# Two-block transformer step on one core: the first weights loaded between the tiles of x, and the first projection begun with the first turned tile

### What does this kernel compute?

```python
def first_block(x, ...):
    h = rms_norm(x, norm_gain)              # 512 x 1024
    z = h @ w_in                            # q 512, six kv parts of 128, gates, ...
    # k_cmp, v_cmp: 32-token blocks, stride 16, + position embedding, MLP
    kc = rms_norm(silu(flat @ w1 + b1) @ w2, k_norm_gain[0])
    # three attention branches share bias = rel_bias[t5_bucket(dist)]
    ...
def second_block(x, c, ...):
    mod = c @ w_ada + b_ada                 # its first parts are summed early
    ...
```

### What does the change do?

The first projection's weights (kv) are no longer loaded after all of x but after its tiles 0 and 1, in two halves with a semaphore each. TensorE turns the tiles 0 and 1, projects tile 0 (pe_kv, new), turns the tiles 2 and 3, and only then makes the line and the turned columns; the other kv tiles follow. The products kw of the tiles 1 to 3, which stood between the ada parts, now stand behind the turned blocks, and the bias behind them; the q tiles alternate with the ada parts 0 to 3. ScalarE computes a root of a constant first, and takes its evictions in the new order; VectorE computes the scalars before it fills the blocks for the compression.

```diff
--- before.py
+++ after.py
@@ -419,6 +419,7 @@
     stage_in = sig(*[f"stage{i}_in" for i in range(4)], step=16)
     xg_in = sig(*[f"xg{i}_in" for i in range(4)], step=16)
     yo_out = sig(*[f"yo{i}_out" for i in range(2)], step=16)
+    kv_late_in = sig("kv_second_half_in", step=16)
     ones_set, norm_act, norm_dve = sig("ones_set", "norm_act", "norm_dve")
     hn_act, hn_dve, conv_dve, cmp_act, cmp_dve = sig("hn_act", "hn_dve", "conv_dve", "cmp_act", "cmp_dve")
     spl_act, spl_dve, rope_act, rope_dve = sig("spl_act", "spl_dve", "rope_act", "rope_dve")
@@ -441,7 +442,12 @@
 
 
     def sp_x(sp, ws):
-        for i in range(NT):
+        for i in range(2):
+            sp.dma_start(xs[:, i, :], A["x"][0, tile(i), :]).then_inc(*x_in[i].up())
+        w = wv(0, 8, 512)
+        sp.dma_start(w[:, 0:4], wsrc(w1in, 512, 512)[:, 0:4]).then_inc(*ring[0].up("kv"))
+        sp.dma_start(w[:, 4:8], wsrc(w1in, 512, 512)[:, 4:8]).then_inc(*kv_late_in.up())
+        for i in range(2, NT):
             sp.dma_start(xs[:, i, :], A["x"][0, tile(i), :]).then_inc(*x_in[i].up())
         sp.dma_start(MISC[:, 0:256], CD[:, CSMALL + 2048:CSMALL + 2304]).then_inc(*more_in.up())
         sp.dma_start(K[:, 129:CSMALL], CD[:, 129:CSMALL]).then_inc(*more_in.up())
@@ -495,12 +501,25 @@
         wp.wait_ge(*gain_in.at())
         wp.wait_ge(*consts_in.at())
         pe.transpose(u.ap[:, 0:8], NG[0:8, :], ident[0:8, 0:8]).then_inc(*u.filled)
-        pe_line(pe, wp, (0, 1))
         pe_xT(pe, wp, 0)
         pe_xT(pe, wp, 1)
-        pe_line(pe, wp, (2, 3))
+        pe_kv(pe, wp, (0,))
         pe_xT(pe, wp, 2)
         pe_xT(pe, wp, 3)
+        pe_line(pe, wp, range(4))
+        pe_cols(pe, wp)
+
+    def pe_kv(pe, wp, tiles):
+        w = wv(0, 8, 512)
+        for i in tiles:
+            u = B.take(0, 8, "kv", i)
+            wp.wait_ge(*u.free)
+            for c in range(8):
+                if c % 4 == 0:
+                    wp.wait_ge(*(kv_late_in.at() if c else ring[0].at("kv")))
+                    wp.wait_ge(*B.use("xT", i, c // 4).out)
+                t = pe.matmul(u.ap, hT[:, c, tile(i)], w[:, c, :], start=c == 0, stop=c == 7)
+            t.then_inc(*u.filled)
 
     def pe_xT(pe, wp, i):
         for q in range(2):
@@ -519,6 +538,8 @@
             for c4 in range(4):
                 t = act.activation(hT[:, 4 + c4, tile(i)], u.ap[:, tile(c4)], ACT.Identity, scale=NGC[:, 4 + c4:5 + c4])
             t.then_inc(*u.read)
+        wa.wait_ge(*ones_set.at("root"))
+        act.activation(HS[:, 1:2], HS[:, 0:1], ACT.Sqrt)
         for i in range(NT):
             wa.wait_ge(*x_in[i].at())
             act.activation(xn1[:, i, :], xs[:, i, :], ACT.Square, accum_out=SS[:, i:i + 1]).then_inc(*norm_act.up("sum", i))
@@ -530,6 +551,7 @@
         turned(3)
 
     def dve_norm(dve, wd):
+        dve.memset(HS[:, 0:1], 1.0).then_inc(*ones_set.up("root"))
         dve.memset(REL[32:33, :], 1.0).then_inc(*ones_set.up())
         u = B.use("gain")
         wd.wait_ge(*u.full)
@@ -548,10 +570,8 @@
             dve.tensor_scalar(xn1[:, i, :], xs[:, i, :], RS[:, i:i + 1], None, ALU.mult).then_inc(*norm_dve.up("xn", i))
             if i:
                 turned(i - 1)
-            if i == 1:
-                dve_line(dve, wd, (0, 1))
         turned(3)
-        dve_line(dve, wd, (2, 3))
+        dve_line(dve, wd, range(4))
 
     def wait_hT(w, i):
         w.wait_ge(*B.use("xT", i, 0).out)
@@ -626,7 +646,6 @@
 
 
     def sp_kvq(sp, ws):
-        sp.dma_start(wv(0, 8, 512), wsrc(w1in, 512, 512)).then_inc(*ring[0].up("kv"))
         sp.dma_start(wv(3, 8, 280)[:, :, 0:256], wsrc(w1in, 1024, 256)).then_inc(*ring[3].up("kw"))
         sp.dma_start(wv(3, 8, 280)[:, :, 256:280], wsrc(w1in, 1792, 24)).then_inc(*ring[3].up("kw"))
         sp.dma_start(wv(1, 8, 512), wsrc(w1in, 0, 512)).then_inc(*ring[1].up("q"))
@@ -642,12 +661,11 @@
                 t = pe.matmul(u.ap[:, 0:nw], hT[:, c, tile(i)], wv(slot, 8, nw)[:, c, :], start=c == 0, stop=c == 7)
             t.then_inc(*u.filled)
 
-    def act_kv(act, wa):
-        for i in range(NT):
+    def act_kv(act, wa, tiles):
+        for i in tiles:
             u = B.use("kv", i)
             wa.wait_ge(*u.full)
             act.activation(KVD[:, i], fv(u.ap, [[64, 4], [0, 2], [1, 64]]), ACT.Copy)
-            wa.wait_ge(*B.use("xT", 3, 0).out)
             act.activation(KV[:, i, 0:256], u.ap[:, 256:512], ACT.Copy).then_inc(*u.read)
 
     def act_q(act, wa):
@@ -3200,17 +3218,14 @@
     def tensor_program(pe):
         wp = Waits(pe)
         pe_norm(pe, wp)
-        pe_tokens(pe, wp, "kv", 0, 512)
+        pe_kv(pe, wp, (1, 2, 3))
         pe_tokens(pe, wp, "kw", 3, 280, (0,))
-        pe_cols(pe, wp)
         pe_blocks(pe, wp)
+        pe_tokens(pe, wp, "kw", 3, 280, (1, 2, 3))
         pe_bias(pe, wp)
-        pe_tokens(pe, wp, "q", 1, 512, (0, 1, 2))
-        pe_ada(pe, wp, 0)
-        pe_tokens(pe, wp, "q", 1, 512, (3,))
-        for i in (1, 2, 3):
+        for i in range(NT):
+            pe_tokens(pe, wp, "q", 1, 512, (i,))
             pe_ada(pe, wp, i)
-            pe_tokens(pe, wp, "kw", 3, 280, (i,))
         pe_ada(pe, wp, 4)
         pe_hidden(pe, wp)
         pe_ada(pe, wp, 5)
@@ -3243,12 +3258,12 @@
         wa = Waits(act)
         act_loads(act, wa)
         act_norm(act, wa)
-        act_kv(act, wa)
-        act_kw(act, wa, (0,))
+        act_kv(act, wa, (0,))
+        act_scalars(act, wa)
+        act_kv(act, wa, (1, 2, 3))
+        act_kw(act, wa, range(NT))
         act_bias(act, wa)
-        act_scalars(act, wa)
         act_q(act, wa)
-        act_kw(act, wa, (1, 2, 3))
         act_headnorm(act, wa)
         act_hidden(act, wa)
         act_u(act, wa, (0,))
@@ -3277,9 +3292,9 @@
         wd = Waits(dve)
         dve_norm(dve, wd)
         dve_cols(dve, wd)
-        dve_st(dve, wd)
         dve_scalars(dve, wd)
         dve_clear(dve, wd)
+        dve_st(dve, wd)
         for p in range(7):
             dve_ada(dve, wd, p, 0, 8)
             if p > 1:
```

### What does the profiler show before the change?

The page is one execution under the profiler, slowest core; times in us unless marked ns, Lnnn a source line. Parts: engine busy times, 40 slices in busy tenths (PEclk is TensorE's granted clock), DMA queues, the critical chain, the costliest instruction groups (busy, mean ns, idle before and its releaser), DMA issues.

```text
span 1295.9 us, 13572 instructions
## 1 busy us (share of the span) xinstructions
PE 1222.4 (94%) x5056; PEld 693.1 (53%) x5056; DVE 559.9 (43%) x1432; ACT 307.7 (24%) x725; POOL 249.4 (19%) x221
## 2 busy tenths in 40 slices
PE   6999999999999999999999989999999999988885
PEld 3555444455544444488884445866674564433342
DVE  2177384376645421217982367522222543222221
ACT  4222634433310000224022245400100221111110
POOL 6100012255520000071510030302300121211100
PEclk9999999999998999999998999999999999998998
DMA  9858104224253204223122011302239499999995
GB/s 331 182 169 229 65 1 130 81 83 144 68 194 119 94 0 147 102 77 125 70 93 102 12 55 38 96 3 65 66 117 395 154 348 400 409 400 407 412 401 187
DMA packets 94935, 212.85 MB, mean 164 GB/s; under 512 B 20109, under 2 KB 54301, under 8 KB 83047
## 3 DMA queue, kind: packets, MB, share of 16 engines
q1 hardware_dynamic: 81344, 190.51, 39.8%
q0 software_dynamic: 10320, 18.80, 5.8%
q10 hardware_dynamic: 3200, 2.61, 0.6%
HBM read 205.20 MB, written 14.75 MB: 170 GB/s over the span
## 4 chain that ended last, share of the span: by engine, by line
PE 75%; SPq 10%; DVE 6%; DMA 4%; ACT 3%; issue 2%; ACTq 0%; POOL 0%; POOLq 0%; DVEq 0%
SPq L2855 8%; PE PS L2317 7%; PE PS L1016 6%; PE PS L642 5%; PE PS L1445 4%; PE PS L2380 4%; PE PS L1525 4%; PE PS L1708 4%; PE PS L1710 4%; PE PS L2488 3%; PE PS L2987 3%; PE PS L1454 2%; DMA AN<-in_w_down 2%; PE PS L1754 2%; PE PS L1766 2%; PE PS L714 2%
## 5 line engine op out<-in xcount | busy, mean ns | idle before, releaser
L1016 PE MATMUL PS<-HT,W 128*128 128x512 f32 x256 | 124.7, 610 | 1.8 <-ACT AN L1180 1.7
L1279 POOL TENSOR_SCALAR AN<-AN,SM 128x128 f32<-128x128 f32 (+3 forms) x64 | 72.4, 1138 | 200.6 <-DVE SM L1382 200.6
L1313 DVE SCALAR_TENSOR_TENSOR AN<-AN,COLA 128x256 f32<-128x256 f32 x168 | 86.0, 512 | 5.6 <-DMA AN<-in_w_ada 0.6
L642 PE MATMUL PS<-W,HT 128*128 128x512 f32 (+1 forms) x192 | 72.0, 533 | 0.0
L2987 PE MATMUL PS<-AN,HT 128*64 128x512 f32 x192 | 61.5, 632 | 10.6 <-DMA X<-in_w_up 6.4
L1016 PEld LDWEIGHTS PS<-HT,W 128*128 128x128 f32 x256 | 44.5, 193 | 38.9 <-issue 35.3
L3072 DVE TENSOR_TENSOR HT<-HT,PS 128x256 f32<-128x256 f32 x16 | 6.7, 421 | 131.5 <-ACT HT L3047 131.5
L2488 PE MATMUL PS<-W,AN 128*128 128x512 f32 x128 | 57.6, 597 | 0.0
L1445 PE MATMUL PS<-HT,W 128*128 128x512 f32 x128 | 57.5, 597 | 0.0
L1260 ACT ACTIVATE AN<-PS,SM 128x128 f32<-128x128 f32 (+3 forms) x64 | 33.6, 525 | 94.3 <-DVE SM L1361 94.0
L2380 PE MATMUL PS<-AN,W 128*128 128x512 f32 x128 | 55.7, 593 | 0.1
(11 more groups left out here) (519 smaller groups left out, 2277.8 us busy)
## 6 DMA issues: line engine op xcount, KB each, us to landing
W<-in_w_in SPq DMA_DIRECT2D x14, 2048.0 KB, 8.4
W<-in_w_down SPq DMA_DIRECT2D x20, 1024.0 KB, 27.3
AN<-in_w_gate SPq DMA_DIRECT2D x17, 1024.0 KB, 25.7
AN<-in_w_up SPq DMA_DIRECT2D x17, 1024.0 KB, 27.9
AN<-in_w_ada SPq DMA_DIRECT2D x16, 1024.0 KB, 5.8
AN<-in_w_down SPq DMA_DIRECT2D x12, 1024.0 KB, 27.3
W<-in_w_gate SPq DMA_DIRECT2D x10, 1024.0 KB, 24.0
W<-in_w_up SPq DMA_DIRECT2D x10, 1024.0 KB, 26.5
```

Of the source, the lines that this page charges most:

```text
L642: t = pe.matmul(u.ap[:, 0:nw], hT[:, c, tile(i)], wv(slot, 8, nw)[:, c, :], start=c == 0, stop=c == 7)
L1016: t = pe.matmul(u.ap, w[:, c, tile(m)], hT[:, c, :], start=c == 0, stop=c == 7)
L1279: pool.tensor_scalar(PU[u % 5][:, 0:n], PU[u % 5][:, 0:n], RSUM[:, u:u + 1], None, ALU.mult).then_inc(*sc_pool.up(u))
L1313: dve.scalar_tensor_tensor(out=a, in0=wt[:, c, :], scalar=ca["c2"][:, c:c + 1], in1=a, op0=ALU.mult, op1=ALU.add).then_inc(*ada_dve.up(p, c))
```

### How long did it take before?

| | |
|---|---|
| median of 3 runs | 1297.11 us (1289.23 to 1298.28) |
| span of the profiled execution | 1295.9 us |
| all runs by the timer (the profile is of an execution beside them) | 1298.28, 1289.23, 1297.11 us |
| TensorE busy | 1222.4 us (94%) |
| VectorE, ScalarE, GpSimd busy | 559.9, 307.7, 249.4 us |
| TensorE's share of the chain that ended last | 75% |

### Did it help?

The kernel needs nearly the same time, 0.35% more.

The changed kernel takes 1299.99 us (median of 20 runs, 1296.18 to 1306.67) against 1296.57 us for the kernel before (20 runs beside it, 1289.23 to 1299.22). The ratio is 1.0035, with a 95% interval of 1.0019 to 1.0051: 4.5 us slower, 2.5 to 6.6.

A forecast was written before the change was run, and what follows sets the result against it. TensorE was taken to set the pace from its first projection to the stretch of the compressed keys; -6.5 + 7.5 + 0.5 to 2 gave +1.5 to 3 on 1297.1; predicted 1298.5 us, range 1290 to 1304.

The forecast's parts named there:

- the forecast sum: Whole kernel: -6.5 early start, +7.5 wait, +0.5 to 2 clock, giving +1.5 to 3 us on 1297.1.
- the early start: TensorE's beginning: projections as if begun at 16.4 instead of about 23 us, winning about 6.5 us, 4 to 8.
- the wait: Ahead of L832's products: TensorE waits about 7.5 us for the compression's second weights, which land 8.2 us after issue.
- the clock: Behind the wait for the second weights: a clock falling in that gap costs perhaps 1 to 2 us more.
- The wait swallows the whole early start: Ahead of L832's products: the wait of about 7.5 us cancels the early start's win of about 6.5 us.
- both terms: In the sum: the early start, -6.5 us, and the wait for the second weights, +7.5 us.
- The first tile's projection: TensorE's beginning: tile 0's projection starts at an estimated 11 us, behind two turned tiles, and ends at about 19.5.
- The line: TensorE's line product, after tile 0's projection: about 1.7 us, ending with the two other tiles at 23.4.
- The bias has its data long before; it costs nothing: The bias, moved behind on TensorE: its data is there long before, so it adds no time.
- What follows moves with TensorE: Stages after the wait for the second weights: later work shifts along with TensorE; no separate size given.

### Why was the prediction right, and which of its terms were off?

**The forecast held: no gain, a little slower.** It said that an early start (the first projection begun with the first turned tile) would be outweighed by a wait for the compression's second weights, +1.5 to 3 us in all. Measured were 4.5 us (2.5 to 6.6) on 1296.6. The main cause is that load: 2 MB go into the buffer of the query weights, so the load starts when the last query tile is done. Before, 13.0 us of other products stood behind that tile; after the change two small ada parts of 0.34 us do, and TensorE stands for 7.77 us. The products behind the wait, those of the compression's hidden layer, are 1.95 us slower, and TensorE is ready for them 3.66 us earlier than before: -3.66 + 7.77 + 1.95 is the +6.06 us by which the trace is late at the gate products ahead of the attention. With the load left out, and the rest of the change in place, the kernel took 1291.1 us, 4.8 us less than before (2.3 to 7.4). With the old beginning (loads, turns and projections as before) and only the new order behind it, it took 1308.7 us, 13.0 more than before (9.1 to 16.9), and the same load, 8.25 us there, stood in the chain.

**The size is partly luck.** The traced +6.06 us is twice the upper end of the forecast sum, and the early start, the wait and the clock all came out on the slow side of what was counted for them. The stated range, 1290 to 1304 us, is 14 us wide and would have held for a gain of 7 us as well. The forecast's own figures also do not quite agree: the clock is put at 1 to 2 us and added as 0.5 to 2, and 1298.5 lies just below its sum on 1297.1, which is 1298.6 to 1300.1.

**"The wait swallows the whole early start": not so.** The early start is kept, and the wait comes on top of it. The load is released by TensorE's own last query tile, so what makes TensorE earlier makes the load earlier. With the old beginning and the new order the load was issued at 102.97 us and the hidden layer's products started at 111.46; with the new beginning it was 98.61 and 107.14, both over 4 us earlier. The times say the same: 13.0 us over the kernel before without the early start (9.1 to 16.9), 4.5 with it (2.5 to 6.6). The forecast's sum, which counts both terms in full, had this right.

**The wait was sized well.** Forecast were about 7.5 us of waiting, by the 8.2 us that the load takes to land; 7.77 came. That number could be read from the profile before, although the load cost nothing there: a transfer that is covered still shows from issue to landing, and the kernel's text says what releases it. The question to ask was what would still cover it in the new order.

**The clock behind the wait came out at the upper end.** Forecast were 1 to 2 us. The granted clock fell while TensorE stood, and the hidden layer's products took 9.01 us instead of 7.06. When ten further products filled the wait, the clock stayed at 1.00 and they took 7.1 us, with the same transfers landing. The Trainium skill says of this, under "What's actually happening" of "TensorE: Matmul & The Clock Gate", that the default state is throttled and that activity releases it. The trace agrees: 0.63 over the 8.5 us in which TensorE stood for 7.77, 0.60 in the 4.9 us after, then 1.00.

**The early start was mis-sized.** Forecast were 6.5 us won (4 to 8); the profile shows 3.66 ahead of the hidden layer, and in the three profiles that have this beginning and this order behind it (the kernel without the load, the changed one, the one with ten products in the wait) it is 2.0, 3.66 and 5.1. The first tile's projection did start at 11.1 us (11 was forecast) and ended at 18.5 (19.5). The terms that failed came behind it. The line was put at 1.7 us and took 3.53: its four products are eight instructions of about 0.43 us, and 1.7 us is the time of four. The turn of tile 3 waited 0.94 us, to which the sum gave nothing, though it had the tiles 2 and 3 of x still landing: they now come behind the weights, and ScalarE, idle for 4.97 us, can square tile 2 only from 15.49 us. So the kv tiles 1 to 3 began at 25.40 us where 23.4 was forecast.

ScalarE's timeline of the changed kernel shows it (start us, us, what, and in brackets the idle time before and what ended it):

```profile
15.49 1.06 ACT L545 ACTIVATE AN<-X 128x1024 f32<-128x1024 f32 x1 [4.97 <-DMA X<-in_x]
...
17.87 1.07 ACT L545 ACTIVATE AN<-X 128x1024 f32<-128x1024 f32 x1
```

Then the kv tiles 1 to 3 took 22.32 us where 20.6 is their time at full clock: the granted clock was 0.55 from 25.4 to 28 us. How long that lasts differs from execution to execution of the same instructions: they took 20.62 us in the kernel whose wait was filled with products and 23.35 in the kernel without the load.

**"The bias has its data long before; it costs nothing": true in its new place, by less than the words say.** It starts there at 64.55 us without a wait; the last of its reads from memory lands at about 57.7. With the old order put back behind the new beginning, the bias was due at 52.8 and waited until 58.1 for the line to come back from memory. So the order could not simply be put back: that kernel had no wait ahead of the hidden layer, but it took 1304.0 us, 7.1 more than before (3.5 to 10.8). Its trace accounts for 3.3 us of that. Its runs had a lower mean clock (0.978 against 0.984 in those of the kernel before beside it); whether that is the rest, and where it is lost, stays open.

**"What follows moves with TensorE": shown, as far as the clocks of two traces agree.** Between the kernel before and the changed one, the shift of 6.06 us was still 6.2 at 368 us. Behind that the two profiled executions differ by their granted clock (0.97 against 0.99 from 300 to 400 us, 0.98 against 1.00 from 600 to 800), and by 710 us the shift is 1.4; the 20 runs of each kernel keep 4.5 us. Between the changed kernel and the one without the load, the 8.1 us ahead of the attention were still 7.5 to 8.1 at the beginning of the experts, some 900 us later.

### What carries over to other kernels?

When work is moved ahead of a tile that frees a buffer, look for the load which that tile releases: its time from issue to landing, against the work that is left between the tile and the load's reader, is the new wait, and it can be read from the profile before. An early start in front of such a wait is not lost, because the load starts earlier too (over 4 us here), but the uncovered wait and the clock that falls in it can cost more than it wins (7.77 and 1.95 us here): cover the wait as well. One reordering often hangs on another (line later, so bias later, so the filler products earlier, so the load bare), so follow each of them to what it had been covering.

### What was not expected of the hardware?

A slow stretch of the clock in the beginning changes the time of the same 48 instructions (kv tiles 1 to 3) from 20.62 to 23.35 us between executions, which is about as much as the early start wins. The short gap ahead of the turn of tile 3 does not explain it: it was 1.38 us in the execution that kept 1.00 throughout, 0.94 in the one that took 22.32 us and 1.22 in the one that took 23.35. What does stays open.

The granted clock of the first microseconds is not to be read as speed. It stands at 1.00 there before and after the change, but the turns took 421 ns each from 7.3 to 10.4 us of the changed kernel and 273 ns from 18.5 us on, and in the kernel before the line's first four instructions took 3.58 us, against 3.53 us for all eight at 21.55 us of the changed kernel.

Over the 20 runs of the changed kernel the mean granted clock goes from 0.978 to 0.985, and the time falls by about 1.0 us for each 0.001 of it (a straight line through the 20 pairs). A change of a few microseconds on 1300 can therefore not be read from one pair of spans. The start times in the stretch that was changed say more, though even there the same beginning differed by 3 us between three executions.
